# Perceptrons' second matrix by seven quarter products over pairs of feature groups, on one Trainium2 core

## What was changed

It acts on all four perceptrons. Groups 0 and 7 keep the direct second matrix. The six groups between them are taken in three pairs: the hidden products of both, and then the second matrix of both at once, by seven quarter products. Each has 4 output tiles of 12 matmuls with 256 tokens, where before a pair had 16 tiles of 12 matmuls with 512 tokens. Pairs of output quarters gather in PSUM before VectorE adds them to `hT`. VectorE makes four sums or differences of feature quarters for each pair, and two of weight blocks. The other sums of weights are made by transfers that GpSimd issues and that add what they read from HBM to what lies in `w_raw`, for the first matrix too: three of 0.5 MB to a group, two of 1 MB to a pair. Weight blocks land in another order, and slots are numbered anew. Every engine's program is written out, without a loop. Some signs are turned, so that sums can be made by additions.

```diff
+    hidden_bank = [[0, 2, 0, 1, 0, 2, 0], [3, 2, 3, 1, 3, 2, 3]]
+    hidden_x = ["b11", "t1", "t2", "b21", "t3", "b22", "t4"]
+    pair_bank = [4, 6, 4, 2, 4, 6, 4]
+    pair_place = [0, 1, 2, 3, 0, 2, 3]
...
+            def pair_source(q, m):
+                n, n2 = w2_block(2 * q + 1), w2_block(2 * q + 2)
+                a11, a21, a12, a22 = raw(n)[:, :], raw(n + 1)[:, :], raw(n2)[:, :], raw(n2 + 1)[:, :]
+                return [a11, a21, a11, a12, a21, a11, a22][m]
...
+                def add_column(g):
+                    n = w1_block(g)
+                    pool.wait_ge(weights_mixed.sem, weights_mixed.at(mixed_at(g)))
+                    if g > 1:
+                        pool.wait_ge(columns_added.sem, columns_added.at(16 * (g - 1)))
+                    pool.dma_start(raw_quarter(n, 0), stream_quarter(n + 1, 0), accum_op=ALU.add).then_inc(columns_added.sem, 16)
...
+                def add_pair_row(q):
+                    n, n2 = w2_block(2 * q + 1), w2_block(2 * q + 2)
+                    landed(pool, n + 1)
+                    pool.wait_ge(rows_added.sem, rows_added.at(pair_rows_at(q) - 16))
+                    pool.dma_start(raw(n + 1)[:, :], stream[n2 + 1, :, :], accum_op=ALU.add).then_inc(rows_added.sem, 16)
+
+                def add_pair_last(q):
+                    n, n2 = w2_block(2 * q + 1), w2_block(2 * q + 2)
+                    pool.wait_ge(weights_mixed.sem, weights_mixed.at(pair_mixed_at(q) + 1))
+                    pool.wait_ge(*lo_done(("m", q, 2)))
+                    pool.wait_ge(lasts_added.sem, lasts_added.at(pair_lasts_at(q) - 16))
+                    pool.dma_start(raw(n)[:, :], stream[n2, :, :], accum_op=ALU.add).then_inc(lasts_added.sem, 16)
+
+                add_row(1)
+                add_column(1)
+                add_last(1)
+                add_row(2)
+                add_row(3)
+                for q in range(PAIRS):
+                    add_column(2 * q + 2)
+                    add_last(2 * q + 2)
+                    add_pair_row(q)
+                    add_column(2 * q + 3)
+                    add_last(2 * q + 3)
+                    add_pair_last(q)
+                    if q < last:
+                        add_row(2 * q + 4)
+                        add_row(2 * q + 5)
...
+                def mix_pair_sum(q):
+                    a11, a21 = pair_source(q, 0), pair_source(q, 1)
+                    dve.wait_ge(rows_added.sem, rows_added.at(pair_rows_at(q)))
+                    dve.wait_ge(*lo_done(("m", q, 0)))
+                    dve.tensor_tensor(a11, a21, a11, ALU.add).then_inc(weights_mixed.sem, 1)
+
+                def mix_pair_column(q):
+                    a11, a21, a22 = pair_source(q, 0), pair_source(q, 1), pair_source(q, 6)
+                    landed(dve, w2_block(2 * q + 2) + 1)
+                    dve.wait_ge(weights_mixed.sem, weights_mixed.at(pair_mixed_at(q)))
+                    dve.wait_ge(*lo_done(("m", q, 1)))
+                    dve.tensor_tensor(a21, a11, a22, ALU.subtract).then_inc(weights_mixed.sem, 1)
...
+                def mix_tokens(q, m):
+                    b11, b12, b21, b22 = (u_of(2 * q + 1 + i)[:, :, cols] for i in range(2) for cols in (FIRST, SECOND))
+                    if m == 1:
+                        dve.wait_ge(operand_lo.sem, operand_at(STEPS * q + 1))
+                        ins = dve.tensor_tensor(b11, b11, b12, ALU.subtract)
+                    elif m == 2:
+                        dve.wait_ge(u_ready.sem, u_ready.at(4 * (2 * q + 2) + 3))
+                        dve.wait_ge(operand_lo.sem, operand_at(STEPS * q + 2))
+                        ins = dve.scalar_tensor_tensor(b11, b22, -1.0, b11, ALU.mult, ALU.subtract)
+                    elif m == 4:
+                        ins = dve.tensor_tensor(b12, b22, b12, ALU.subtract)
                     else:
-                        dve.wait_ge(c.hi_made.sem, at(lambda g: b0 + 4 * g + s - 2))
-                    dve.tensor_tensor(slot_half(c.wlo, s), sources[s][0], slot_half(c.whi, s).bitcast(F32), ALU.subtract) \
-                       .then_inc(step_lo.sem if s < SMALL else c.lo_made.sem, 1)
-
-                def relu_tile(t):
-
-                    dve.wait_ge(c.tile_done.sem, tile0 + t + 1)
-                    dve.scalar_tensor_tensor(whole[t][0], c.ps[:, t, :], 0.0, whole[t][1], ALU.max, ALU.mult).then_inc(relu_ready.sem, 1)
-
-                def add_part(at, p, kept, step):
-
-                    x, row = pieces[p]
-                    dve.wait_ge(copied.sem, at(lambda g: copied.at(3 * g + kept + 1)))
-                    dve.wait_ge(c.tile_done.sem, at(lambda g: tile0 + ends[4 * g + 1] + step + 1))
-                    dve.tensor_tensor(x, partial_sums[kept], product(step), ALU.add).then_inc(added.sem, 1)
-                    dve.wait_ge(added.sem, at(lambda g: added.at(3 * g + p + 1)))
-                    dve.scalar_tensor_tensor(x, x, 0.0, row, ALU.max, ALU.mult).then_inc(relu_ready.sem, 1)
-
-                def last_part(at):
-                    x, row = pieces[3]
-                    dve.wait_ge(c.tile_done.sem, at(lambda g: tile0 + ends[4 * g + 1] + 7))
-                    dve.scalar_tensor_tensor(x, product(6), 0.0, row, ALU.max, ALU.mult).then_inc(relu_ready.sem, 1)
-
-                def u_part(h, at, shift, p):
-                    dve.wait_ge(u_hi_ready.sem, at(lambda g: u_hi_ready.at(4 * (g + shift) + p + 1)))
-                    x, hi, lo = (pieces[p][0], u_place(u_hi, p, h), u_place(u_lo, p, h)) if shift else (u[:, p, :], u_hi[0][:, p, :], u_lo[0][:, p, :])
-                    dve.tensor_tensor(lo, x, hi.bitcast(F32), ALU.subtract).then_inc(u_lo_ready.sem, 1)
-
-                def sum_part(at, t, ends_at):
-                    dve.wait_ge(c.tile_done.sem, at(lambda g: tile0 + ends_at(g) + t + 1))
-                    dve.tensor_tensor(c.hT[:, t, :], c.hT[:, t, :], c.ps[:, 4 + t % 4, :], ALU.add).then_inc(sum_taken.sem, 1)
-
-                def group(g, at):
-                    a11, a12, a21, a22, _ = factors(2)
-                    weights_landed(dve, at, lambda g: 4 * g + 2)
-                    weights_landed(dve, at, lambda g: 4 * g + 3)
-                    if g:
-                        dve.wait_ge(weights_mixed.sem, at(lambda g: weights_mixed.at(4 * g)))
-                    mix(at, 0, s1, a21, a22, ALU.add)
-                    mix(at, 1, a21, a11, a21, ALU.subtract)
-                    step_part(at, 0)
-                    step_part(at, 1)
-                    if g == 0:
-                        relu_tile(2)
-                        relu_tile(3)
-                    mix(at, 2, a11, s1, a11, ALU.subtract)
-                    if g:
-                        for t in range(4, 8):
-                            sum_part(at, t, lambda g: ends[4 * g - 1])
-                    step_part(at, 2)
-                    step_part(at, 3)
-                    mix(at, 3, a12, a12, a11, ALU.subtract)
-                    step_part(at, 4)
-                    if g == 0:
-                        mixed.lo_part(dve, 3)
-                        for t in range(4):
-                            u_part(0, at, 0, t)
-                    dve.wait_ge(u_lo_ready.sem, at(lambda g: u_lo_ready.at(4 * g + 4)))
-                    add_part(at, 0, 0, 1)
-                    step_part(at, 5)
-                    step_part(at, 6)
-                    add_part(at, 1, 2, 4)
-                    lo_part(at, lambda g: 4 * g + 4)
-                    add_part(at, 2, 1, 5)
-                    last_part(at)
-                    u_part(g + 1, at, 1, 0)
-                    u_part(g + 1, at, 1, 1)
-                    lo_part(at, lambda g: 4 * g + 5)
-                    u_part(g + 1, at, 1, 2)
-                    u_part(g + 1, at, 1, 3)
-                    for t in range(4):
-                        sum_part(at, t, lambda g: ends[4 * g + 3])
+                        dve.wait_ge(operand_lo.sem, operand_at(STEPS * q + 4))
+                        ins = dve.scalar_tensor_tensor(b21, b11, -1.0, b21, ALU.mult, ALU.subtract)
+                    ins.then_inc(hidden_mixed.sem, 1)
+
+                def operand_part(q, m):
+                    dve.wait_ge(operand_hi.sem, operand_hi.at(4 + STEPS * q + m + 1))
+                    dve.tensor_tensor(place(u_lo, pair_place[m]), operand_raw(q, m), place(u_hi, pair_place[m]).bitcast(F32), ALU.subtract) \
+                       .then_inc(operand_lo.sem, 1)
...
+                def sum_pair(q, m):
+                    rows, cols, op = [(0, FIRST, ALU.add), (4, SECOND, ALU.subtract), (0, SECOND, ALU.add), (0, FIRST, ALU.add),
+                                      (4, SECOND, ALU.subtract), (0, SECOND, ALU.add), (4, FIRST, ALU.subtract)][m]
+                    h = c.hT[:, rows:rows + 4, cols]
+                    dve.wait_ge(sum_taken.sem, sum_taken.at(8 + STEPS * q + max(0, m - 2)))
+                    dve.wait_ge(c.tile_done.sem, done["m", q, m])
```

(179 more changed lines are left out.)

523 lines of the change are left out of this document (383 added, 140 removed).

## What the kernel has to compute

```python
def squared_relu_mlp(h, w1, w2):
    return jnp.square(jax.nn.relu(h @ w1)) @ w2
...
    for layer in range(DEPTH):
...
        h = h + squared_relu_mlp(rms_norm(h, norm_mlp_w[layer]), mlp_w1[layer], mlp_w2[layer])
...
    for l in range(DEPTH):
...
        x = x + squared_relu_mlp_2(rmsnorm(x, ff_ln[l]), ff_w1[l], ff_w2[l])
```

## The kernel as it stood

| what | value |
|---|---|
| time, median of 3 runs | 3468.84 us (3464.49 to 3470.57) |
| the profiled execution's own time | 3467.6 us |
| its span in the trace | 3465.8 us |
| TensorE (PE) busy | 3329.9 us, 96% |
| VectorE (DVE) busy | 2214.2 us, 64% |
| ScalarE (ACT) busy | 1485.6 us, 43% |
| GpSimd (POOL) busy | 143.1 us, 4% |
| DMA | 289.99 MB, mean 84 GB/s |
| mean granted TensorE clock | 0.977 of full speed |

### One profiled run, no edit

The page is one execution under the profiler, slowest core; times in us unless marked ns, Lnnn a source line. Parts: engine busy times, 40 slices in busy tenths (PEclk is TensorE's granted clock), DMA queues, the critical chain, the costliest instruction groups (busy, mean ns, idle before and its releaser), DMA issues. The chain is left out here.

```text
span 3465.8 us, 59195 instructions
## 1 busy us (share of the span) xinstructions
PE 3329.9 (96%) x24228; PEld 2858.4 (82%) x24228; DVE 2214.2 (64%) x3136; ACT 1485.6 (43%) x2376; POOL 143.1 (4%) x202
## 2 busy tenths in 40 slices
PE   8889899999999899999999989999999999999998
PEld 6787798888878599888877869888888767988887
DVE  5645676776644776777667468577752555857775
ACT  5322244534333744543334144543332575444432
POOL 0210000000000000000000200000000252000000
PEclk9999999999999899999999899999999999999999
DMA  4003132222331031222221023122231102312221
GB/s 160 17 4 114 61 110 86 85 98 97 121 113 61 32 128 74 97 98 97 102 83 68 2 79 141 61 98 97 97 137 67 37 2 74 144 64 98 97 97 49
DMA packets 43747, 289.99 MB, mean 84 GB/s; under 512 B 5587, under 2 KB 6355, under 8 KB 9996
## 3 DMA queue, kind: packets, MB, share of 16 engines
q1 hardware_dynamic: 43532, 286.93, 22.5%
HBM read 284.79 MB, written 2.12 MB: 83 GB/s over the span
## 5 line engine op out<-in xcount | busy, mean ns | idle before, releaser
L320 DVE TENSOR_TENSOR w_lo<-w_raw,w_hi 128x2048 fp32r<-128x2048 f32 (+1 forms) x137 | 311.8, 2276 | 204.6 <-ACT w_hi L312 204.3
L1477 PE MATMUL ps<-mlp_u_hi,w_lo 128*128 128x512 f32 x1024 | 404.5, 395 | 0.0
L1475 PE MATMUL ps<-mlp_u_hi,w_hi 128*128 128x512 f32 x1024 | 404.4, 395 | 0.0
L1476 PE MATMUL ps<-mlp_u_lo,w_hi 128*128 128x512 f32 x1024 | 404.4, 395 | 0.0
L1205 ACT ACTIVATE w_hi<-w_raw 128x1024 fp32r<-128x1024 f32 x168 | 174.1, 1053 | 406.6 <-PE ps L1477 386.2
L1330 DVE TENSOR_TENSOR hT<-hT,ps 128x512 f32<-128x512 f32 x256 | 170.8, 684 | 205.9 <-PE ps L1477 205.9
L312 ACT ACTIVATE w_hi<-w_raw 128x2048 fp32r<-128x2048 f32 (+1 forms) x137 | 259.6, 1895 | 87.5 <-PE ps L1477 68.6
L1301 DVE TENSOR_TENSOR w_lo<-w_raw,w_hi 128x1024 fp32r<-128x1024 f32 x168 | 202.7, 1222 | 123.3 <-ACT w_hi L1205 123.3
L1457 PE MATMUL ps<-a_x_hi,w_lo 128*128 128x256 f32 x896 | 252.8, 282 | 0.0
L1458 PE MATMUL ps<-a_x_lo,w_hi 128*128 128x256 f32 x896 | 252.6, 282 | 0.0
L1456 PE MATMUL ps<-a_x_hi,w_hi 128*128 128x256 f32 x896 | 252.1, 281 | 0.0
(11 more groups left out here) (636 smaller groups left out, 8345.4 us busy)
## 6 DMA issues: line engine op xcount, KB each, us to landing
w_raw<-in_weights SPq DMA_DIRECT2D x255, 1024.0 KB, 4.9
x_mem<-in_mem SPq DMA_DIRECT2D x4, 1024.0 KB, 4.8
hT<-in_x SPq DMA_DIRECT2D x1, 2048.0 KB, 9.6
d_bias<-bias_rows SPq DMA_DIRECT2D x1, 2048.0 KB, 7.8
n_w<-in_cmp_w SPq DMA_DIRECT2D x1, 2048.0 KB, 7.5
out_h<-hT SPq DMA_DIRECT2D x8, 256.0 KB, 2.2
t_xi<-in_ret_xi SPq DMA_DIRECT2D x1, 1024.0 KB, 7.3
w_raw<-in_weights SPq DMA_DIRECT2D x2, 512.0 KB, 3.3
```

What stands on the lines that cost most here:

```text
L320: dve.tensor_tensor(self.wlo[b % SPLIT][:, 0:width], self.raw[b % RAW][:, 0:width], self.whi[b % SPLIT][:, 0:width].bitcast(F32), ALU.subt ...
L1475: pe.matmul(c.ps[:, 4 + i, :], whi[:, k, cols], u_hi[g % 2][:, k, :], start=k == 0, stop=False)
L1476: pe.matmul(c.ps[:, 4 + i, :], whi[:, k, cols], u_lo[g % 2][:, k, :], start=False, stop=False)
L1477: mm = pe.matmul(c.ps[:, 4 + i, :], wlo[:, k, cols], u_hi[g % 2][:, k, :], start=False, stop=k == 3)
```

## A guess before measuring

TensorE's matmul stream was taken to bound the kernel inside the perceptrons. 58 us less stream (3469 to 3411 us), with 10 us allowed for waits and turns between stages, gave 3421 us, range 3405 to 3462.

## Measured

New time over old: 0.9948, so faster.

| | before | changed |
|---|---|---|
| time, median | 3466.86 us (20 executions, 3459.78 to 3473.02) | 3446.35 us (20 executions, 3431.76 to 3468.49) |
| ratio to before | | 0.9948, 95% interval 0.9929 to 0.9966 |
| profiled execution: its time, its span | 3467.6 us, 3465.8 us | 3461.99 us, 3460.1 us |
| mean granted TensorE clock of single executions | 0.975 to 0.980 (20 run beside the experiments) | 0.967 to 0.980 |

The change made the kernel faster, by about half a per cent: 20 us of median, where 48 were forecast. The profiled execution is one of the slow-clocked ones (0.970), so its span says little of the change. The stages have to be read one by one.

The account below looks back on a forecast made before the run.

Parts of the forecast that it names:

- the stream: TensorE's matmuls in the perceptrons: a pair's second matrix falls from 44.8 to 40.0 us, 58 us less over all pairs.
- What bounds the kernel: Inside the perceptrons TensorE, busy for all of 42.60 us, sets the time unless preparing engines or transfers fall behind.
- The allowance for waits: Over the twelve pairs, 10 us for TensorE's waits on preparation and transfers and for the turns between stages.
- VectorE's load: In a pair, 10 us more work for VectorE: some 69 us in 80, or 87% where it was 70%.
- the order of its program: VectorE's program puts waits for TensorE's steps before splits that TensorE needs soon; covered by the 10 us for waits.
- The adding transfers: In each pair they stand in chains: VectorE's mix, transfer, split by both engines, step; slower than a plain 1 MB's 4.9 us.
- the strongest way to a slower kernel: Adding transfers take two or three times a plain one, every pair waits 7 us or more, about 3495 us; slower: 0.12.
- Removing the loop: Writing out every engine's program without the loop gives nothing, as TensorE shows no gap at it.

## Review

### Why the prediction was right in the stream and wrong in the sum

**The outcome's cause, in one place.** 48 us less were forecast (57.6 of matmul stream less 10 for waits), and 20 were measured. 27.4 us went into TensorE's waits for VectorE's part of the weight split, twice in each of the twelve pairs. About 30 us are left of the stream, and the executions at a mean granted clock of 0.975 or more show them: 3437.2 us in the median against 3466.9 us of before. About 9 us more of the median go with the clock: in 8 of 20 executions it was under 0.975, and the median of all 20 is 3446.35 us.

**What bounds the kernel, and the stream: right.** It was said that TensorE's stream sets the time in the perceptrons and that a pair's second matrix falls from 44.8 to 40.0 us, because the distance between starts nearly halves with the token width. The four perceptrons shrank from 1372.3 to 1343.8 us. With the 27.4 us of waits taken off they would be 1316.4 us; computed were 1372.3 - 57.6 = 1314.7 us. That these lie so close is partly luck. A matmul of the pair products came 0.117 us after the one before, not 0.119, so a pair's second matrix takes 39.4 us, and without any gap of TensorE the perceptrons take 1369.9 us before and 1306.4 us changed, 63.5 us less. The gaps, all counted, grew by 35.1 us (from 2.4 to 37.5): beside the 27.4, 2.9 us on the matmul behind such a wait, and most of the rest in waits for a partial sum that ScalarE copies in group 1.

**The allowance for waits: wrong in size, and this is the step that failed.** Ten us were allowed for all twelve pairs; they took 27.4. The prediction had VectorE's load right (69 us of 80 estimated, 68.40 of 81.77 measured) and named the order of its program as a danger, but put only these 10 us against it. The price could have been read. Split weights lie in two slots, so a pair product's weights can be split only while one other product runs, 5.7 us (48 matmuls at 0.119). ScalarE's rounding (1.9 us) and VectorE's rest (2.3 us) follow one another and take 4.2 us of it, so anything over 1.5 us that stands ahead of them stops TensorE. Ahead of product 2 (counted from 0), ScalarE had a squaring that waited for VectorE's last quarter of the hidden features; putting the rounding ahead of that squaring, nothing else, took this wait from 15.5 us to 0.0 and the perceptrons from 1343.8 to 1326.2 us. Ahead of product 3, 11.4 us, VectorE had three other steps ahead of its split. With its split moved one place forward as well, nothing stood there, but 11.3 us stood ahead of products 5 and 6 instead, and the perceptrons took 1326.8 us: nothing was won. So both waits were faults of order, and behind the second lies another limit, told next.

**The adding transfers: slower as feared, not what stopped the changed kernel, but what stops it next.** They were named as the strongest way to a slower kernel, in chains of a mix by VectorE, a transfer, a split and then the step. They are slow: 10.3 us in the median for 1 MB (8.4 to 12.2) where a plain one takes 4.8, and 6.0 us for half of that. The Trainium skill, page "DMA: Bandwidth & Descriptors", section "Issuing engines are not separate DMA queues", says that transfers from GpSimd and from the other engines run on the same 16 DMA engines and interleave; the trace agrees: the 79 plain ones in `w_raw` that an adding one overlapped took 6.4 us in the median, the other 178 took 4.8 (43 of the 79 also lay beside another plain one). In the changed kernel this cost next to nothing: all 23.5 us of TensorE's waits ahead of pair products on the page end with VectorE's split, and the rounding of product 5's weights, which the 1 MB transfer completes, waited for it in 2 of the 12 pairs. With both waits for order taken away it waited in all 12, began 0.02 us after the landing (8.8 to 10.3 us after the issue), and VectorE stood idle for 1.0 to 2.5 us. So the 11.3 us ahead of products 5 and 6 there are the chain that the prediction named, hidden in the changed kernel by the earlier waits. Whether an earlier issue, or VectorE making this sum, would win them back was not tried. VectorE did not slow down beside the transfers (2289 ns for a split of a whole block in the pairs, 2291 ns for the same outside them).

**The clock: not in the prediction at all.** The delta stage between the second and third perceptron has many small matmuls with gaps, and TensorE drops to 1.2 GHz in it in every trace. In the changed kernel's trace it later goes down once more, for 51.2 us on end of dense small matmuls, and the stage took some 20 us longer than before. That makes 44.4 us more at half clock in all, or 0.006 of the mean clock, about what lies between the two traces (0.970 and 0.977). Where the slow executions without a trace lost their time is not seen. With the new form in the last two perceptrons alone, behind that stage, no execution in 10 had a mean clock under 0.975; with it in the first two, 2 of 10 had. Over all kernels that were not held, it is 12 in 36 with the new form ahead of the stage and 0 in 47 without. Holding TensorE 0.82 us longer just ahead of the stage, the changed kernel had 0 of 6 and a median of 3438.57 us, 8 us better with more work in it. Of 12 executions of the old kernel held 2.57 us longer, 1 had it, at 3490.43 us, where the untouched one had none in 37; one such execution could be luck (about 1 in 4). In the eight traces the long first stretch at half clock begins 7.1 to 7.7 us into the stage in the four with no second one, and 8.4 to 8.7 us in the four with one. That where the stage meets the clock's steps decides, and that perceptrons 7 us shorter have shifted it, fits all of this but is argued, not shown. The Trainium skill, page "TensorE: Matmul & The Clock Gate", part 1, says that the monitor behind the clock is free-running, so that the same kernel can meet it at another phase from run to run; the scatter among executions of one kernel fits that. What stays open is the rate: why the old kernel never met it badly, and why the held old kernel did so less often than the changed one. Six executions without it, where 8 in 20 had it, could by themselves be luck (0.6 to the sixth power is 5 in 100), and the changed kernel was not run without the hold beside them.

**Removing the loop** was put at nothing. No run takes it alone, so that is not shown.

### What to carry to other kernels

When a stream is shortened, compute the time that its slots leave for preparation (here 5.7 us for one product, 4.2 us of it needed) and look at each engine's in-order program for what stands ahead of each preparation; a step that waits for another engine does not belong there. When a wait is taken away and another comes up, follow the new one back step by step before blaming the busiest engine: VectorE was at 84% of the period, but the new wait ended in a transfer while VectorE stood idle. If a stage far from the change runs at another clock than before, compare it by itself: part of a measured difference can lie there, and repeated executions and their mean clock show how much.

### What the runs showed of the hardware

An adding transfer of 1 MB from HBM into SBUF, issued by GpSimd, took 10.3 us in the median from issue to landing (11.1 us at one of its two places in a pair, 8.5 us at the other), one of 0.5 MB 6.0 us, a plain one of 1 MB 4.8 us, or 6.4 us where an adding one overlapped it. A dense run of small matmuls stayed at half clock for 51.2 us although TensorE was busy for all of the 40 us in its middle (193 matmuls in 10 us where the full clock gives 348). In eight traces the four with the first long stretch of half clock at 7.1 to 7.7 us into the stage had no second one, the four with it at 8.4 to 8.7 us did (three times 51.2 us, once 23.9 us). With 256 tokens a matmul costs 0.119 us in the hidden products and 0.117 us in the pair products, with 512 tokens 0.233 us, so halving the tokens cost 2% of the columns' time or less.
